# RMSNorms between the blocks of an encoder: token sums on 128x4, one product that spreads the reciprocal root, gate and weight applied at the eviction

## The chip, the cores and the metric

One core of one Trainium2 chip runs the whole program. The metric is device time in microseconds (us) of one execution; the median of three runs is given. All tensors are float32. Large matrix products split both operands into a high and a low part and add three products.

## The reference, cut to what matters

Two request groups of 256 tokens go through two layers of width 1024: a bidirectional RWKV-7 mixer and a gated MLP with a depthwise convolution, then grouped-query attention and another such MLP. Every sub-layer is sandwiched between two RMSNorms, with scale, shift and gate from a conditioning vector:

```python
def _rmsnorm(x, g, eps=NORM_EPS):
    return x * lax.rsqrt(jnp.mean(x * x, axis=-1, keepdims=True) + eps) * g

h = _rmsnorm(x, ng[0]) * (1 + sc_m) + sh_m      # pre-norm
out = mixer(h)
x = x + g_m * _rmsnorm(out, ng[1])              # post-norm
h = _rmsnorm(x, ng[2]) * (1 + sc_f) + sh_f      # pre-norm
f = _conv_ffn(h, w_up, conv_w, conv_b, w_down)
x = x + g_f * _rmsnorm(f, ng[3])                # post-norm
```

So one block's post-norm is followed at once by the next block's pre-norm; there are four post-norms, and three pre-norms besides the very first one.

## The kernel before

The residual `x_res` lies with features on the 128 partitions: 8 tiles (`KT`) of 128 features by 512 tokens. A norm needs a sum over features, that is over partitions and tiles. A product on the tensor engine (PE) with `ones` (every entry 1/1024) gives it: each row of the 128x512 result holds the mean square of every token, already spread over the partitions.

**Post-norm.** The last weight product of a block (`square` for the two output projections, `down_round` for the MLPs) goes tile by tile into PSUM. For each tile the scalar engine (ACT) squares it (line 1112), copies it out (line 1156 or 1196), and makes the high part of the weights two pieces ahead (`high`, line 1144); the gpsimd engine (POOL) makes their low part (`low`, line 2013). The vector engine (DVE) adds the squares into `out_sum` (line 1557). After the last tile PE makes the mean (line 547), ACT takes the root of 128x512 (line 1117), DVE the reciprocal (line 1508). Then, per tile, DVE (`OWN_PRODUCTS`) or POOL (the other five, line 2044) multiplies by it (line 1571), and DVE adds the gated product to `x_res` in two halves, one per sequence (line 1578):

```python
last = V.scalar_tensor_tensor(xs, tmp4[k % NTMP][:, q * SEQ:(q + 1) * SEQ], gs[:, k, q:q + 1], xs,
                              ALU.mult, ALU.add)
```

Here `gs` is gate times weight (line 1504), `tmp4` a ring of four tiles that DVE and POOL share.

**Pre-norm.** As each tile of `x_res` is finished, ACT squares it (line 1104) into one of two buffers, and PE adds it up (line 520). Then come the root (line 1106), the reciprocal (line 1508), `gs` (line 1504), the product (line 1539), scale and shift on ACT (line 1126), the high part on POOL or ACT (lines 2005, 1131), the low part on DVE (line 1517). The first piece of the next block takes them tile by tile. After the layer-1 MLP there is no pre-norm: the result is stored, two tiles to a transfer.

Each engine runs its own instructions in program order, and semaphores tie them together; no planner reorders them. The attention block already takes sums per query head the other way round: line 1029 holds the squares as weights and streams two columns of `ones`, and lines 1434 and 1928 take root and reciprocal on 128x4.

Of the kernel before, what the change touches and what calls it, by code (L numbers as in the profile page):

```python
# [21 lines left out]
ALU = mybir.AluOpType  # L22
# [3 lines left out]
P = 128  # L26
# [10 lines left out]
C = 64  # L37
# [75 lines left out]
def encoder_trunk(nc, xT, cT, params, consts, ada_w, proj_w, lora_a, pair_w, gate_w, sel_w, rw_o, at_kv, at_q, at_o,  # L113
# [7 lines left out]
    with ctx:  # L121
# [16 lines left out]
        warm = sb("warm", [P, 4])  # L138
# [91 lines left out]
        hsum = gm_flat[:, 6 * TOK:7 * TOK]  # L230
        mixb = kb_flat
# [54 lines left out]
        OWN_PRODUCTS = (0, 3, 6)  # L286
# [13 lines left out]
        pair_ada_in, ada_done, gains_in = sem("pair_ada_in"), sem("ada_done"), sem("gains_in")  # L300
# [11 lines left out]
        root, rstd = sem("root"), sem("rstd")  # L312
        scaled, out_scaled = sem("scaled"), sem("out_scaled")
# [23 lines left out]
        tr, tr_in, ident_in, ident_back = sem("tr"), sem("tr_in"), sem("ident_in"), sem("ident_back")  # L337
# [11 lines left out]
        x_back = sem("x_back")  # L349
# [61 lines left out]
        def _(sp):  # L411
# [79 lines left out]
            sp.dma_start(x_res[:], xT).then_inc(x_back, 16)  # L491
# [19 lines left out]
        def _(pe):  # L511
            mm, tp = nc.tensor.matmul, nc.tensor.transpose
            norms = [0]

            def norm_sums():

                base = norms[0] * KT
                for k in range(KT):
                    pe.wait_ge(sq_ready, base + k + 1)
                    mm(ps[:, 0, :], ones, sq2[k % 2], start=(k == 0), stop=(k == KT - 1)).then_inc(sq_used, 1)  # L520
                norms[0] += 1

# [20 lines left out]
            def output_sum():  # L543

                sums[0] += 1
                pe.wait_ge(out_sq_added, 2 + sums[0] * KT)
                mm(ps[:, 7, :], ones, out_sum, start=True, stop=True).then_inc(out_sum_mm, 1)
# [68 lines left out]
            norm_sums()  # L616
# [132 lines left out]
            def first_factors(q):  # L749

                pe.wait_ge(ident_in, q + 1)
                for c in range(NCH):
                    for lo, hi in halves:
                        last = mm(ps[lo:hi, 2, c * C:(c + 1) * C], mt[lo:hi, 0, c, :], ident[lo:hi, lo:hi], start=True, stop=True)
                last.then_inc(mmm[0], 1)
                pe.wait_ge(ident_back, q + 1)
                for c in range(NCH):
                    o = slice(c * C, (c + 1) * C)
                    for lo, hi, a, b in across:
                        swapped = mm(ps[a:b, 5, o], ident[lo:hi, lo:hi], xc[lo:hi, 1, c, :], start=True, stop=True)  # L760
                        last = mm(ps[lo:hi, 3, o], xc[lo:hi, 1, c, :], ident[lo:hi, lo:hi], start=True, stop=True)
                    if c == NCH - 1:
                        swapped.then_inc(side_mm, 1)
                last.then_inc(mmm[1], 1)
# [324 lines left out]
        def _(act):  # L1089
# [5 lines left out]

            def norm_squares():

                base = pres[0] * KT
                for k in range(KT):
                    if base + k >= 2:  # L1100
                        act.wait_ge(sq_used, base + k - 1)
                    if norms[0]:
                        act.wait_ge(scaled_used, (norms[0] - 1) * KT + k + 1)
                    A(sq2[k % 2], x_res[:, k, :], ACT.Square).then_inc(sq_ready, 1)
                act.wait_ge(sq_used, base + KT)
                A(rs, ps[:, 0, :], ACT.Sqrt, bias=ct[:, K_EPS:K_EPS + 1]).then_inc(root, 1)
                norms[0] += 1
                pres[0] += 1
# [5 lines left out]
            def output_root():  # L1114
                outs[0] += 1
                act.wait_ge(out_sum_mm, outs[0])
                A(rs, ps[:, 7, :], ACT.Sqrt, bias=ct[:, K_EPS:K_EPS + 1]).then_inc(root, 1)
                norms[0] += 1
# [33 lines left out]
            def square():  # L1152
                for m in range(KT):
                    used(w.n + m)
                    output_squares(m, m % 2, ps[:, m % NRAW, :])
                    A(mix_out[:, m, :], ps[:, m % NRAW, :], ACT.Copy).then_inc(copied, 1)

                    high(w.n + m + 2, (m + 2) % NRAW, w.slot[(m + 2) % NRAW] + (m + 2) // NRAW)
                w.add(KT)

            def mlp(l, last_mlp):
# [27 lines left out]
                def down_round(i, ahead):  # L1189
                    for s in range(2):  # L1190
                        for h in range(2):
                            n = w.n + NRAW * i + 2 * s + h
                            used(n)
                            if h == 1:
                                output_squares(2 * i + s, s, ps[:, 4 + s, :])
                                A(o_res[:, bass.ds(2 * i + s, 1), :], ps[:, 4 + s:5 + s, :], ACT.Copy).then_inc(copied, 1)
                            r = (2 * s + h + 2) % NRAW
                            if s == 0 or ahead:
                                high(n + 2, r, w.slot[r] + i + s, D if s == 1 and ahead == D else PIECE)
# [8 lines left out]
                with act.Fori(0, KT // 2 - 1) as i:  # L1208
# [285 lines left out]
        def _(dve):  # L1494
# [10 lines left out]

            def inverse_root():
                dve.wait_ge(root, norms[0] + 1)
                return V.reciprocal(rs, rs)  # L1508
# [20 lines left out]
            def pre_norm(l, norm, scale_part, hi=None):  # L1529
                own.wait()  # L1530
                own(inverse_root())
                gains(l, norm, scale_part, True)
                own.wait()
                base = norms[0] * KT
                for k in range(KT):
# [3 lines left out]
                    V.tensor_tensor(tmp4[k % NTMP], x_res[:, k, :], rs, ALU.mult).then_inc(scaled, 1)  # L1539
# [20 lines left out]
            def post_norm(l, norm, gate_part, src):  # L1560

                gains(l, norm, gate_part, False)
                own.wait()
                inverse_root().then_inc(rstd, 1)
# [3 lines left out]
                for k in range(KT):  # L1568
                    if k in OWN_PRODUCTS:
                        dve.wait_ge(scaled_used, base + k - NTMP + 1)  # L1570
                        own(V.tensor_tensor(tmp4[k % NTMP], src[:, k, :], rs, ALU.mult))
                    else:
                        others[0] += 1
                        dve.wait_ge(out_scaled, others[0])
                    for q in range(NSEQ):
                        xs = x_res[:, k, q * SEQ:(q + 1) * SEQ]
                        own.wait()
                        last = V.scalar_tensor_tensor(xs, tmp4[k % NTMP][:, q * SEQ:(q + 1) * SEQ], gs[:, k, q:q + 1], xs,  # L1578
                                                      ALU.mult, ALU.add)
                    last.then_inc(scaled_used, 1)  # L1580
# [44 lines left out]
            own(inverse_root())  # L1625
# [175 lines left out]
            def stage(i):  # L1801
# [3 lines left out]
                if solves:  # L1805
# [8 lines left out]
                    V.tensor_tensor(xc[:, 1], nt[:, 1], eight(ct[:, K_M1 + C:K_M1 + 2 * C]), ALU.mult).then_inc(ident_back, 1)  # L1814
# [81 lines left out]
            for i in range(-1, KT + 1):  # L1896
                stage(i)
            for k in range(KT):
                low_input(o_res[:, k, :], o_lo[:, k, :], o_hi[:, k, :])
            add_output_squares()  # L1900
            biases(ADA * MC, LATE_FIRST * MC)
            dve.wait_ge(x_back, 16)
            post_norm(0, 1, 2, mix_out)
            pre_norm(0, 2, 4, h_hi)
            mlp(0)
            biases(LATE_FIRST * MC, DEPTH * 6 * KT)
            add_output_squares()
            post_norm(0, 3, 5, o_res)
# [69 lines left out]
            heads(3, False)  # L1978
            for k in range(KT):
                low_input(o_res[:, k, :], o_lo[:, k, :], o_hi[:, k, :])  # L1980
            add_output_squares()
            post_norm(1, 1, 2, mix_out)
            pre_norm(1, 2, 4, h_hi)
            mlp(1)
            add_output_squares()
            post_norm(1, 3, 5, o_res)
# [3 lines left out]
        def _(pool):  # L1990
# [64 lines left out]
            def ident(q):  # L2055

                pool.wait_ge(sys_in, q + 1)
# [132 lines left out]
```

## Time and profile before

| | us |
|---|---|
| median of 3 runs (1919.33 to 1922.46) | 1919.57 |
| the profiled execution | 1919.39 |
| its span, first to last instruction | 1917.6 |
| PE busy in the span | 1699.7 (89%) |
| DVE, ACT, POOL busy | 887.2, 729.7, 588.4 |

What lies around the span is thus 1.8 us. A busy PE need not be PE at its peak; the profile also gives the clock that TensorE was granted (PEclk: 1.00 is 2.4 GHz, 0.50 is 1.2 GHz). Idle time of an engine matters only where the next step waits for it.

### The profile page before, as it was taken

What the parts mean: (1) busy time and instruction counts of PE and PEld (TensorE: products, weight loads), DVE (VectorE), ACT (ScalarE), POOL (GpSimd) and SP (SyncE); (2) the same over time, 40 slices, a digit from 0 to 9 for tenths busy, and PEclk for the clock granted to TensorE, in tenths of its full rate; (3) what the DMA queues carried; (4) which work ended last, traced back from release to release, by engine and by line L of the source; (5) the groups of instructions that cost most, each with busy time, mean ns of one, the idle gap of its engine ahead of it and who ended that gap; (6) DMA issues with size and microseconds to landing.
All of it is one profiled execution on the core that took longest, in us unless ns stands there. A gap on an engine that the chain in (4) does not pass through costs nothing.

```text
span 1917.6 us, 45737 instructions
## 1 busy us (share of the span) xinstructions
PE 1699.7 (89%) x20260; PEld 1343.7 (70%) x20260; DVE 887.2 (46%) x1151; ACT 729.7 (38%) x1134; POOL 588.4 (31%) x298
## 2 busy tenths in 40 slices
PE   4999768999899987959999999958979599999995
PEld 1777357887788876727777888836767388888884
DVE  2755555576666743273333440055542644444103
ACT  3422334444344422344433332234653444443221
POOL 0433032222112200333333444433113344444442
PEclk8999889999999998979999999988988799999998
DMA  7231000110111000516654232202111122233321
GB/s 309 87 121 44 28 7 8 48 53 15 48 48 53 28 5 25 198 48 270 235 186 156 91 112 93 90 11 66 33 55 55 33 88 94 92 98 104 106 75 44
DMA packets 43884, 161.13 MB, mean 84 GB/s; under 512 B 3664, under 2 KB 18256, under 8 KB 40912
## 3 DMA queue, kind: packets, MB, share of 16 engines
q1 hardware_dynamic: 43728, 158.75, 23.9%
q8 instruction: 134, 2.20, 0.5%
q14 instruction: 22, 0.18, 0.0%
HBM read 156.64 MB, written 2.10 MB: 83 GB/s over the span
## 4 chain that ended last, share of the span: by engine, by line
PE 84%; DVE 8%; ACT 3%; issue 3%; POOL 1%; DMA 1%; ACTq 0%; DVEq 0%; SPq 0%; POOLq 0%
PE ps L534 15%; PE ps L535 15%; PE ps L536 15%; PE ps L797 3%; PE ps L635 2%; PE ps L636 2%; PE ps L637 2%; PE ps L561 2%; PE ps L835 2%; DVE x_res L1578 2%; PE ps L789 1%; PE ps L815 1%; DVE area L1508 1%; PE ps L776 1%; PE ps L650 1%
## 5 line engine op out<-in xcount | busy, mean ns | idle before, releaser
L2013 POOL TENSOR_TENSOR split_w<-raw_w,split_w 128x1024 fp32r<-128x1024 f32 (+1 forms) x148 | 380.6, 2571 | 725.9 <-ACT split_w L1144 725.9
L535 PE MATMUL ps<-h_lo_pad,split_w 128*128 128x512 f32 x800 | 321.9, 402 | 0.0
L1144 ACT ACTIVATE split_w<-raw_w 128x1024 fp32r<-128x1024 f32 (+1 forms) x148 | 167.2, 1129 | 349.9 <-PE ps L536 349.7
L534 PE MATMUL ps<-h_hi,split_w 128*128 128x512 f32 x704 | 283.6, 403 | 17.0 <-DVE h_lo_pad L1517 16.7
L536 PE MATMUL ps<-h_hi,split_w 128*128 128x512 f32 x704 | 279.8, 397 | 0.0
L534 PE MATMUL ps<-ff_hi,split_w 128*128 128x512 f32 x448 | 179.1, 400 | 8.3 <-DVE h_lo_pad L1517 8.3
L534 PEld LDWEIGHTS ps<-h_hi,split_w 128*128 128x128 f32 x704 | 133.9, 190 | 68.1 <-issue 29.1
L535 PEld LDWEIGHTS ps<-h_lo_pad,split_w 128*128 128x128 f32 x800 | 152.3, 190 | 33.7 <-issue 0.5
L536 PE MATMUL ps<-ff_hi,split_w 128*128 128x512 f32 x448 | 175.9, 393 | 0.0
L1592 DVE SCALAR_TENSOR_TENSOR ffs<-ffs,fcur 128x512 f32<-128x512 f32 x44 | 82.5, 1876 | 176.6 <-ACT ffs L1177 176.6
L1557 DVE TENSOR_TENSOR sx<-sx,ffs 128x512 f32<-128x512 f32 x32 | 22.2, 692 | 290.0 <-ACT ffs L1112 290.0
L536 PEld LDWEIGHTS ps<-h_hi,split_w 128*128 128x128 f32 x704 | 133.3, 189 | 32.0
L535 PE MATMUL ps<-ff_lo,split_w 128*128 128x512 f32 x352 | 136.9, 389 | 0.0
L534 PEld LDWEIGHTS ps<-ff_hi,split_w 128*128 128x128 f32 x448 | 85.1, 190 | 30.4 <-issue 9.2
L536 PEld LDWEIGHTS ps<-ff_hi,split_w 128*128 128x128 f32 x448 | 84.8, 189 | 18.3
L2052 POOL TENSOR_TENSOR split_p<-o_res,split_p 128x1024 fp32r<-128x1024 f32 x24 | 57.9, 2413 | 128.6 <-ACT split_p L1255 128.6
L635 PE MATMUL ps<-x_split,split_p 128*128 128x512 f32 x192 | 77.8, 405 | 18.5 <-DVE x_split L1652 10.1
L1600 DVE TENSOR_TENSOR ffs<-ffs,ps 128x512 f32<-128x512 f32 x44 | 30.3, 688 | 123.6 <-ACT ffs L1181 123.6
L1112 ACT ACTIVATE ffs<-ps 128x512 f32<-128x512 f32 x32 | 19.1, 598 | 166.1 <-PE ps L536 166.1
L636 PE MATMUL ps<-x_split,split_p 128*128 128x512 f32 x192 | 77.1, 402 | 0.0
L637 PE MATMUL ps<-x_split,split_p 128*128 128x512 f32 x192 | 76.9, 400 | 0.0
L535 PEld LDWEIGHTS ps<-ff_lo,split_w 128*128 128x128 f32 x352 | 66.1, 188 | 13.7
(271 smaller groups left out, 3343.4 us busy)
## 6 DMA issues: line engine op xcount, KB each, us to landing
raw_w<-in_ffn_up SPq DMA_DIRECT2D x88, 512.0 KB, 3.6
raw_w<-in_ffn_down SPq DMA_DIRECT2D x32, 704.0 KB, 4.0
late_a<-in_ada_w SPq DMA_DIRECT2D x7, 2048.0 KB, 8.2
late_b<-in_ada_w SPq DMA_DIRECT2D x7, 2048.0 KB, 9.9
o_res<-in_proj_w SPq DMA_DIRECT2D x24, 512.0 KB, 3.6
area<-in_ada_w SPq DMA_DIRECT2D x12, 1024.0 KB, 6.1
area<-in_ada_w SPq DMA_DIRECT2D x4, 2048.0 KB, 21.5
x_res<-in_xT SPq DMA_DIRECT2D x2, 2048.0 KB, 11.6
```

The costliest lines, as they stand in the source:

```text
L534: mm(bank, wh[:, o:o + P], hi[:, t], start=(t == 0), stop=False)
L535: mm(bank, wh[:, o:o + P], lo[:, t], start=False, stop=False)
L536: last = mm(bank, wl[:, o:o + P], hi[:, t], start=False, stop=(t == total - 1))
L561: last = mm(bank[g:g + CG, :], csil[:, k, :], blk[:, k, :], start=(k < NCG), stop=(k >= KT - NCG))
L635: mm(ps[:, m, :], wh[:, o:o + P], xh, start=(k == 0), stop=False)
L636: mm(ps[:, m, :], wh[:, o:o + P], xl, start=False, stop=False)
L637: last = mm(ps[:, m, :], wl[:, o:o + P], xh, start=False, stop=(k == KT - 1))
L797: last = mm(ps[lo:hi, 2 + n, c * C:(c + 1) * C], xc[lo:hi, n, c, :], mt[lo:hi, n, c, :], start=True, stop=True)
L1144: A(split_w[:, r % 2, 0, 0:cols], raw_w[:, r, 0:cols], ACT.Copy).then_inc(w_hi, 1)
L1592: own(V.scalar_tensor_tensor(seqs(conv[s]), u_pad[s][:, :, 0:SEQ], fcur[:, s, 0:1], seqs(conv[s]), ALU.mult, ALU.add))
L2013: G.tensor_tensor(split_w[:, r % 2, 1, 0:cols], raw_w[:, r, 0:cols], split_w[:, r % 2, 0, 0:cols].bitcast(F32), ALU.subtract).then_inc(w_l ...
L2052: G.tensor_tensor(split_p[:, n % 2, 1], raw_p[:, n % NRAW, :], split_p[:, n % 2, 0].bitcast(F32), ALU.subtract).then_inc(proj_lo, 1)
```

## The change

It touches the seven norms after the first. PE now takes the sums with the squares as weights and two columns of `ones` as the moving operand, four products per tile, so that the sums lie with tokens on the partitions (128x4). Root (ACT) and reciprocal (DVE) run on 128x4. DVE then writes them into a 128x512 tile with four diagonals (`diag`), and one product with `ones` on PE (`spread`) gives the 128x512 tile with the value in every partition. The pre-norm's products read it from PSUM; for the post-norm ACT copies it to `rs`, since POOL reads it too. Gate and weight are applied when a block's result is evicted (`gained`: two ACT instructions per tile, in place of one copy), after the squares are taken from PSUM; the post-norm is then a product and a sum per tile. `output_gains` writes gate times weight ahead of the output projection or ahead of the down products; the pre-norm's `gains` stands ahead of its wait for the root. DVE's own products are tiles 0, 1 and 4 instead of 0, 3 and 6. Three semaphores are merged or freed, and the MLP's down loop on ACT is written out in place of a hardware loop, since `gs` is addressed by tile.

```diff
-        warm = sb("warm", [P, 4])
+        warm = sb("warm", [P, 8])
+        roots = warm[:, 4:8]
...
+        diag = hsum
...
-        OWN_PRODUCTS = (0, 3, 6)
+        OWN_PRODUCTS = (0, 1, 4)
...
-            sp.dma_start(x_res[:], xT).then_inc(x_back, 16)
+            sp.dma_start(x_res[:], xT).then_inc(x_in, 16)
...
+            def first_norm_sums():
+                for k in range(KT):
+                    pe.wait_ge(sq_ready, k + 1)
+                    mm(ps[:, 0, :], ones, sq2[k % 2], start=(k == 0), stop=(k == KT - 1)).then_inc(sq_used, 1)
+                norms[0] += 1
+            def token_sums(bank, squares, first, final):
+                for b in range(4):
+                    last = mm(ps[:, bank, 2 * b:2 * b + 2], squares[:, b * P:(b + 1) * P], ones[:, 0:2],
+                              start=(first and b == 0), stop=final, skip_group_check=True)
+                return last
+            def spread(bank):
+                spreads[0] += 1
+                pe.wait_ge(diag_in, spreads[0])
+                mm(ps[:, bank, :], ones, diag, start=True, stop=True).then_inc(spread_mm, 1)
             def norm_sums():
                 base = norms[0] * KT
                 for k in range(KT):
                     pe.wait_ge(sq_ready, base + k + 1)
-                    mm(ps[:, 0, :], ones, sq2[k % 2], start=(k == 0), stop=(k == KT - 1)).then_inc(sq_used, 1)
+                    token_sums(0, sq2[k % 2], k == 0, k == KT - 1).then_inc(sq_used, 1)
                 norms[0] += 1
+                spread(5)
...
                 pe.wait_ge(out_sq_added, 2 + sums[0] * KT)
-                mm(ps[:, 7, :], ones, out_sum, start=True, stop=True).then_inc(out_sum_mm, 1)
+                token_sums(7, out_sum, True, True).then_inc(out_sum_mm, 1)
+                spread(6)
...
+            def token_roots(bank):
+                A(roots, ps[:, bank, 0:8].rearrange("p (b x) -> p b x", x=2)[:, :, 0], ACT.Sqrt,
+                  bias=ct[:, K_EPS:K_EPS + 1]).then_inc(root, 1)
+            def gained(dst, bank, k):
+                act.wait_ge(gains_in, outs[0] + 2)
+                for q in range(NSEQ):
+                    last = A(dst[:, k, q * SEQ:(q + 1) * SEQ], bank[:, q * SEQ:(q + 1) * SEQ], ACT.Identity, scale=gs[:, k, q:q + 1])
+                last.then_inc(copied, 1)
...
                 act.wait_ge(sq_used, base + KT)
-                A(rs, ps[:, 0, :], ACT.Sqrt, bias=ct[:, K_EPS:K_EPS + 1]).then_inc(root, 1)
+                if pres[0]:
+                    token_roots(0)
+                else:
+                    A(rs, ps[:, 0, :], ACT.Sqrt, bias=ct[:, K_EPS:K_EPS + 1]).then_inc(root, 1)
...
                 act.wait_ge(out_sum_mm, outs[0])
-                A(rs, ps[:, 7, :], ACT.Sqrt, bias=ct[:, K_EPS:K_EPS + 1]).then_inc(root, 1)
+                token_roots(7)
+                act.wait_ge(spread_mm, 2 * outs[0] - 1)
+                A(rs, ps[:, 6, :], ACT.Copy).then_inc(rstd, 1)
...
-                    A(mix_out[:, m, :], ps[:, m % NRAW, :], ACT.Copy).then_inc(copied, 1)
+                    gained(mix_out, ps[:, m % NRAW, :], m)
...
-                                A(o_res[:, bass.ds(2 * i + s, 1), :], ps[:, 4 + s:5 + s, :], ACT.Copy).then_inc(copied, 1)
+                                gained(o_res, ps[:, 4 + s, :], 2 * i + s)
...
-                with act.Fori(0, KT // 2 - 1) as i:
+                for i in range(KT // 2 - 1):
                     down_round(i, PIECE)
...
             def inverse_root():
                 dve.wait_ge(root, norms[0] + 1)
-                return V.reciprocal(rs, rs)
+                own.wait()
+                own(V.reciprocal(roots, roots))
+                own.wait()
+                V.scalar_tensor_tensor(diag.rearrange("p (b t) -> p b t", b=4), ident.unsqueeze(1).broadcast_to([P, 4, P]), float(D),
+                                       roots.unsqueeze(2).broadcast_to([P, 4, P]), ALU.mult, ALU.mult).then_inc(diag_in, 1)
+                spreads[0] += 1
+                dve.wait_ge(spread_mm, spreads[0])
+            def output_gains(l, norm, part_):
+                g = pt[:, C_NORM + (4 * l + norm) * KT:C_NORM + (4 * l + norm + 1) * KT].unsqueeze(2).broadcast_to([P, KT, NSEQ])
+                m = mod[:, (6 * l + part_) * KT:(6 * l + part_ + 1) * KT, :]
+                own.wait()
+                V.tensor_tensor(gs[:], m, g, ALU.mult).then_inc(gains_in, 1)
...
             def pre_norm(l, norm, scale_part, hi=None):
-                own.wait()
-                own(inverse_root())
                 gains(l, norm, scale_part, True)
-                own.wait()
+                inverse_root()
...
-                    V.tensor_tensor(tmp4[k % NTMP], x_res[:, k, :], rs, ALU.mult).then_inc(scaled, 1)
+                    V.tensor_tensor(tmp4[k % NTMP], x_res[:, k, :], ps[:, 5, :], ALU.mult).then_inc(scaled, 1)
...
-            def post_norm(l, norm, gate_part, src):
-                gains(l, norm, gate_part, False)
-                own.wait()
-                inverse_root().then_inc(rstd, 1)
+            def post_norm(src):
+                inverse_root()
...
                         own(V.tensor_tensor(tmp4[k % NTMP], src[:, k, :], rs, ALU.mult))
+                        own.wait()
...
-                    for q in range(NSEQ):
-                        xs = x_res[:, k, q * SEQ:(q + 1) * SEQ]
-                        own.wait()
-                        last = V.scalar_tensor_tensor(xs, tmp4[k % NTMP][:, q * SEQ:(q + 1) * SEQ], gs[:, k, q:q + 1], xs,
-                                                      ALU.mult, ALU.add)
-                    last.then_inc(scaled_used, 1)
+                    V.tensor_tensor(x_res[:, k, :], x_res[:, k, :], tmp4[k % NTMP], ALU.add).then_inc(scaled_used, 1)
...
-                    V.tensor_tensor(xc[:, 1], nt[:, 1], eight(ct[:, K_M1 + C:K_M1 + 2 * C]), ALU.mult).then_inc(ident_back, 1)
+                    V.tensor_tensor(xc[:, 1], nt[:, 1], eight(ct[:, K_M1 + C:K_M1 + 2 * C]), ALU.mult).then_inc(sys_in, 1)
...
+            biases(ADA * MC, LATE_FIRST * MC)
+            output_gains(0, 1, 2)
             for k in range(KT):
                 low_input(o_res[:, k, :], o_lo[:, k, :], o_hi[:, k, :])
             add_output_squares()
-            biases(ADA * MC, LATE_FIRST * MC)
-            dve.wait_ge(x_back, 16)
-            post_norm(0, 1, 2, mix_out)
+            dve.wait_ge(x_in, 32)
+            post_norm(mix_out)
             pre_norm(0, 2, 4, h_hi)
             mlp(0)
             biases(LATE_FIRST * MC, DEPTH * 6 * KT)
+            output_gains(0, 3, 5)
             add_output_squares()
-            post_norm(0, 3, 5, o_res)
+            post_norm(o_res)
             pre_norm(1, 0, 1, att_hi)
...
+            output_gains(1, 1, 2)
             for k in range(KT):
                 low_input(o_res[:, k, :], o_lo[:, k, :], o_hi[:, k, :])
...
+            output_gains(1, 3, 5)
             add_output_squares()
-            post_norm(1, 3, 5, o_res)
+            post_norm(o_res)
```

## Rows read from the trace of the kernel before

**Rows 1.** Page, part 4: the chain's shares of the span by engine.
```profile
PE 84%; DVE 8%; ACT 3%; issue 3%; POOL 1%; DMA 1%; ACTq 0%; DVEq 0%; SPq 0%; POOLq 0%
```

**Rows 2.** Windows: three norm stages; start:end, length, busy (count), PEclk, DMA, GB/s.
```profile
816.70:847.00 30.30, 11.24 (x20) 3.50 (x19) 24.13 (x30) 11.17 (x19) 10.58 (x11) 0.75 0.00 0
...
1259.10:1290.00 30.90, 11.36 (x19) 3.43 (x18) 23.76 (x29) 12.29 (x19) 10.44 (x7) 0.76 0.00 0
...
1894.20:1917.60 23.40, 1.17 (x3) 0.30 (x2) 17.53 (x22) 3.06 (x4) 7.48 (x5) 0.62 0.22 90
```

**Rows 3.** Chain that ended last, norm stages: start, length, engine, tile, line.
```profile
823.50 0.70 DVE area L1571
...
1263.28 3.36 DVE area L1508
...
1266.67 0.70 DVE area L1571
...
1280.18 2.00 PE ps L520 x4
...
1282.99 3.36 DVE area L1508
...
1286.37 0.18 DVE gs L1504
...
1286.68 0.70 DVE area L1539
...
1901.05 0.70 DVE area L1571
```

**Rows 4.** Timeline, second norm stage: ACT, POOL, POOL, DVE; start, length, [idle before].
```profile
1261.20 1.28 ACT L1117 ACT_TABLE_LOAD   x1
...
1261.26 2.34 POOL L2013 TENSOR_TENSOR split_w<-raw_w,split_w 128x1024 fp32r<-128x1024 f32 x1 [5.98 <-ACT split_w L1144]
...
1266.71 1.77 POOL L2044 TENSOR_TENSOR area<-o_res,area 128x512 f32<-128x512 f32 x1 [3.12 <-DVE area L1508]
...
1267.40 1.37 DVE L1578 SCALAR_TENSOR_TENSOR x_res<-area,gs,x_res 128x256 f32<-128x256 f32 x1
```

**Rows 5.** One line each: minimum/median/maximum ns, first and last start, form.
```profile
L1578 DVE SCALAR_TENSOR_TENSOR x_res<-area,gs,x_res x64: 470/479/1491, 824.2 to 1914.1; 128x256 f32<-128x256 f32 x64
...
L1595 DVE SCALAR_TENSOR_TENSOR ffs<-ffs,fcur x44: 750/752/753, 862.3 to 1774.3; 128x512 f32<-128x512 f32 x44
...
L1517 DVE TENSOR_TENSOR o_lo<-o_res,o_hi x16: 677/681/2884, 769.8 to 1449.5; 128x512 fp32r<-128x512 f32 x16
...
L1434 ACT ACTIVATE area<-ps,ct x8: 263/263/276, 1335.8 to 1420.1; 128x4 f32<-128x4 f32 x8
...
L1928 DVE RECIPROCAL area<-area x8: 169/171/173, 1338.7 to 1427.6; 128x4 f32<-128x4 f32 x8
...
L1443 ACT ACTIVATE area<-ps,pt x8: 667/668/687, 1325.1 to 1415.1; 128x512 f32<-128x512 f32 x8
```

**Rows 6.** Windows, line 1029 alone: PE busy (count), weight loads, PEclk, DMA, GB/s.
```profile
1330.20:1331.40 1.20, 0.95 (x8) 0.97 (x8) 1.00 0.30 120
1335.40:1337.40 2.00, 1.87 (x8) 1.78 (x8) 0.50 0.54 215
1364.20:1370.90 6.70, 1.71 (x8) 1.96 (x8) 0.50 0.26 78
```

**Rows 7.** Windows, columns as in Rows 2: second norm stage, then an attention stretch.
```profile
1259.20:1265.10 5.90, 1.12 (x2) 0.30 (x2) 2.59 (x3) 3.95 (x5) 2.34 (x1) 1.00 0.00 0
1265.20:1270.90 5.70, 0.00 (x0) 0.00 (x0) 5.63 (x6) 0.63 (x1) 3.83 (x3) 0.50 0.00 0
1270.90:1275.30 4.40, 4.36 (x5) 1.51 (x6) 4.36 (x7) 1.26 (x2) 2.23 (x2) 0.50 0.00 0
1275.40:1282.20 6.80, 5.76 (x12) 1.62 (x10) 4.76 (x9) 3.13 (x5) 1.41 (x1) 1.00 0.00 0
...
1364.20:1370.90 6.70, 6.70 (x21) 5.65 (x20) 0.69 (x1) 1.82 (x4) 0.00 (x0) 0.50 0.26 78
```

More of the change, by code:

```diff
@@ L299, in encoder_trunk @@
         ada_in = [sem(f"ada_in{n}") for n in range(ADA)]
-        pair_ada_in, ada_done, gains_in = sem("pair_ada_in"), sem("ada_done"), sem("gains_in")
+        pair_ada_in, ada_done = sem("pair_ada_in"), sem("ada_done")
         proj_in = [sem(f"proj_in{r}") for r in range(NRAW)]
@@ L312, in encoder_trunk @@
         root, rstd = sem("root"), sem("rstd")
+        diag_in, spread_mm, gains_in = sem("diag_in"), sem("spread_mm"), sem("gains_in")
         scaled, out_scaled = sem("scaled"), sem("out_scaled")
@@ L336, in encoder_trunk @@
         sys, sys_in, gram, gram_in = sem("sys"), sem("sys_in"), sem("gram"), sem("gram_in")
-        tr, tr_in, ident_in, ident_back = sem("tr"), sem("tr_in"), sem("ident_in"), sem("ident_back")
+        tr, tr_in, ident_in = sem("tr"), sem("tr_in"), sem("ident_in")
         side_mm, side_in = sem("side_mm"), sem("side_in")
@@ L513, in _ @@
             norms = [0]
+            spreads = [0]
+            def first_norm_sums():
[12 more added lines that the diff above has]
+                mm(ps[:, bank, :], ones, diag, start=True, stop=True).then_inc(spread_mm, 1)
             def norm_sums():
@@ L615, in _ @@
             ada(0)
-            norm_sums()
+            first_norm_sums()
             for n in range(1, ADA):
@@ L755, in first_factors @@
                 last.then_inc(mmm[0], 1)
-                pe.wait_ge(ident_back, q + 1)
+                pe.wait_ge(sys_in, 2 * q + 2)
                 for c in range(NCH):
@@ L1504, in gains @@
                 own(V.scalar_tensor_tensor(gs[:], m, 1.0 if pre else 0.0, g, ALU.add, ALU.mult))
+            spreads = [0]
             def inverse_root():
                 dve.wait_ge(root, norms[0] + 1)
-                return V.reciprocal(rs, rs)
+                own.wait()
[10 more added lines that the diff above has]
+                V.tensor_tensor(gs[:], m, g, ALU.mult).then_inc(gains_in, 1)
             highs = [0, 0]
@@ L1624, in _ @@
             own.wait()
-            own(inverse_root())
+            dve.wait_ge(root, 1)
+            own(V.reciprocal(rs, rs))
             def normed(k):
@@ L1981, in _ @@
             add_output_squares()
-            post_norm(1, 1, 2, mix_out)
+            post_norm(mix_out)
             pre_norm(1, 2, 4, h_hi)
             mlp(1)
+            output_gains(1, 3, 5)
             add_output_squares()
-            post_norm(1, 3, 5, o_res)
+            post_norm(o_res)
         @block.gpsimd
@@ L2055, in ident @@
             def ident(q):
-                pool.wait_ge(sys_in, q + 1)
+                pool.wait_ge(sys_in, 2 * q + 1)
                 one = ct[:, K_EYE:K_EYE + C].unsqueeze(1).broadcast_to([P, NCH, C])
```

1 line of the change is left out of this document (removed).

## Prediction

> **What bounds the kernel now.** I read the chain of waits by engine first. PE carries 84% of it, DVE 8% [rows 1]: the program is bound by PE's products, and DVE is on the path in a few places only. Windows over the seams between two blocks show them. In three of four stages (the third is like the second) PE, which is else at work without a gap, has some 11 us of work in 30 us; DVE is busy 24 [rows 2]. The chain in order of time shows what those seams consist of [rows 3]. From the last product of the block to the post-norm's first product it takes 6.8 us in stage 1 (816.7 to 823.50), 7.6 in stages 2 and 3 (1259.1 to 1266.67), 6.85 in stage 4 (1894.2 to 1901.05). Post-norm, squares and sums take 15.5 (1266.67 to 1280.18 + 2.00). From there to the pre-norm's first product it is 4.5 (to 1286.68), with another reciprocal of 3.36 in it. So every microsecond saved in these four stages counts in full, and every one added too. The timeline and the single lines give the prices, and windows with PEclk tell at which clock PE works there [rows 4 to 7].
>
> **The change part by part.** Times below count from the end of a block's last product.
>
> *Up to the post-norm's factor.* Squares and their sum stay: about 1.4 us until `out_sum` is whole. The token sums are the eight passes of line 1029: 0.95 at full clock [rows 6], so 2.45; in place of 1.12 for the two passes with 512 columns [rows 7], no gain to speak of. ACT meanwhile evicts with two scaled halves instead of one copy. The nearest row with a scale from memory is 0.67 for 512 columns [rows 5]; half the columns, overlapping, I put at 0.35 each, so 0.7 instead of 0.5 (bounds: no more than now, and twice 0.67). So `high` (1.06) ends near 2.35. In stages 2 to 4 the table load of 1.28 follows [rows 4], then the root on 128x4, 0.26, and the reciprocal, 0.17 instead of 3.36 [rows 3, 5]. `diag` could then start at 3.1 in stage 1 and at 4.2 in stages 2 and 3.
>
> There it meets POOL. `low` starts when `high` ends, near 2.4, and takes 2.34 [rows 4]. While POOL runs, DVE's line 1578 stands: POOL ended at 1266.71 + 1.77 = 1268.48, DVE's 128x256, under way since 1267.40, at 1268.77, 0.29 later [rows 4]; it takes 0.48 otherwise and 1.49 at most [rows 5]. `diag` is the same instruction on 512 columns, 0.75 alone [rows 5]. Behind POOL it ends 0.55 after it: 4.75 + 0.55 = 5.3 in stages 1 to 3, whatever the root saved. The old reciprocal had one operand and ran through.
>
> The Trainium skill, "ScalarE: Activation LUTs", section "What ACT_TABLE_LOAD costs", has a price for the scaled halves: 186 ns, 0.833 ns a column, 93 ns more for a scale from memory, 93 ns less back to back. By an estimate from it a half takes 0.40 us; `low` and with it `diag` would come 0.1 us later, which makes the sum 0.3 larger. No row before shows such a half from PSUM.
>
> Then `spread`, two passes with 512 columns: 1.12 at full clock, and at half clock 0.87 from pass to pass (4.36 / 5), 2.1 with the end of the second [rows 7]. PE has by then been nearly idle for 5 us; the old stage fell to half clock by 1265.2, 6 us after the last product, even with the 512-column sum in between that now goes [rows 7]. I take 2.1 in stages 1 to 3, with 1.12 as the bound, and 1.12 in stage 4, where nothing holds `diag` up. The copy to `rs` is 0.6. The first product starts at 5.3 + 2.1 + 0.6 and three hand-overs, 8.1: **+1.3** in stage 1, **+0.5** in stages 2 and 3. Stage 4: table load done at 2.6, `diag` at 3.95, `spread` at 5.1, 5.85 in all: **-1.0**.
>
> *Product and sum.* Line 1578 has 16 instructions in a norm; they become 8 sums of 128x512. But DVE's products and sums read two operands in SBUF, and such an instruction stands behind POOL as well: line 1517, 0.68 alone, took 2.88 once [rows 5]. So DVE and POOL go on taking turns: a POOL product ends 1.12 after the DVE instruction before it (1266.67 + 0.70 to 1268.48 [rows 3, 4]), a DVE one of 512 columns 0.55 after POOL's. In order: product 0 ends at 0.7, POOL's 2 at 1.8, sum 0 at 2.35, POOL's 3 at 3.5, product 1 at 4.0, sum 1 at 4.75, sum 2 at 5.35, POOL's 5 at 6.5, sum 3 at 7.0, POOL's 6 at 8.15, product 4 at 8.7, POOL's 7 at 9.8, sums 4 to 7 at 10.35 to 12.2. Now it is 13.5 (1901.05 to the last of line 1578 at 1914.1 + 0.47 [rows 3, 5]). In stage 4 the stores follow: **-1.3**.
>
> *The pre-norm's sums.* In stages 1 to 3 the sums on PE follow instead. Before, five passes of 512 columns were enough to bring the clock back up at 1275.4, in the middle of the post-norm [rows 7]. The new ones stream 2 columns a pass. In the attention block PE was busy for 6.7 us without a gap, with eight such passes among 256-column ones, and the clock stayed at half all that time [rows 7]. So I take half clock for all eight sums: 1.71 each behind other work, 1.87 alone [rows 6]. Tile 0's square is there at 3.1, tile 1's at 5.5 (sum 1 and 0.7 for the square); from then on PE is behind: 5.5 + 7 x 1.71 + 0.2 = 17.7 against 15.5: **+2.2**. At full clock it would be 0.95 each, and the last DVE sum would rule: 14.8.
>
> *From the sums to the pre-norm's product.* Root 0.26, reciprocal 0.17, `diag` 0.75 (POOL is idle), `spread` 2.1, five hand-overs of 0.05: 3.5 against 4.5: **-1.0**. `gains` costs nothing ahead of the root: DVE waits for PE there; uncovered it is 0.3 (1286.37 to 1286.68 [rows 3]). What follows is paced by ACT's affines, not by the product.
>
> *Two starts.* `output_gains` stands ahead of the low parts on which the output projections start, with `biases` too in layer 0: one and two small DVE instructions at up to 0.3 [rows 3], so 0 to 0.9; I take 0.65 in all. Ahead of the down products it hides behind whole weight pieces. The merged semaphores change no order, and the written-out loop adds none on the path.
>
> **Sum.** Stage 1: 1.3 + 2.2 - 1.0 = 2.5. Stages 2 and 3: 0.5 + 2.2 - 1.0 = 1.7 each. Stage 4: -2.3. Starts: 0.65. In all +4.25 on the profiled 1919.39 (span 1917.6 and 1.8 around it): 1923.6. The profiled execution is 0.2 below the median of the runs shown. With the spreads of stages 1 to 3 at full clock it is +1.3; with all small bounds against it, +6.5.
>
> **The rivals.**
>
> *The clock comes up during the sums* (ends on the other side). PE works on sums for 12 us almost without a gap. If that lifts the clock near the fourth sum, the sums end at 14.8 and the last spread takes 1.12: 2.9 + 1.0 less in each of three stages, 4.25 - 11.6 = -7.4: 1912. A rise before the seventh sum is enough to make a stage gain. Against it: the attention stretch [rows 7]; for it: that stretch is one, and has no eight sums in a row. The Trainium skill, "TensorE: Matmul & The Clock Gate", Part 1, ties the full clock to sustained matmul activity and excepts no narrow matmul; by that rule the time is the 1912 of this rival. The attention stretch does not agree with it. Chance 0.18.
>
> *The sums do not run on from tile to tile.* Each tile waits for its own square; if the loads are not pulled ahead over that wait, a tile costs 1.87 and a hand-over of 0.1 instead of 1.71, seven times, three stages: 5.5 more, 1929. The 1.71 was read where the operands were ready. Chance 0.14.
>
> *Plain sums do not stand behind POOL.* Then POOL's five products end at 7.5 and DVE at 8.3, stage 4 gains 3.9 more and each other stage 1.6: 1915. Line 1517's 2.88 speaks against it. Chance 0.04.
>
> **How the numbers follow.** The forecast has 0.62; its own range is 1920.5 to 1926, from the bounds. About 0.2% (3.8 us) is what a measurement of this kernel can tell from no change; the forecast lies on that edge, so 0.34 of it is slower and 0.28 same. Slower: 0.34 + 0.14, and the tail, 0.5. Faster: 0.16 of the first rival and 0.04. Same: 0.3. The range reaches to the first rival and nearly to the second: 1911 to 1928.
>
> **What would show it.** Right: in stages 1 to 3 `diag` takes 1 to 2 us and ends 0.55 after `low`; PEclk stays at half from the spread to the next block's first piece; the passes of the tile sums lie 0.21 us apart; the sums end near 17.7 us after the post-norm's first product. Wrong: PEclk at 1.00 in the sums, passes 0.11 apart, a spread of 1.1 in the pre-norm, or sums of 0.7 on DVE beside a running POOL.

## The result, and the profile after

The changed kernel takes 1926.27 us (median of 17 runs, 1921.38 to 1933.09), the kernel before, run beside it, 1919.67 (17 runs): a ratio of 1.0033, 95% interval 1.0025 to 1.0042, which is 6.3 us slower (4.8 to 8.1). The forecast was 1923.6, +4.25 on the profiled execution before.

The chain of waits by engine, beside [rows 1]: PE's share rose by two points, DVE's fell by two.

```profile
PE 86%; DVE 6%; ACT 4%; issue 2%; POOL 1%; DMA 1%; ACTq 0%; SPq 0%; DVEq 0%; POOLq 0%
```

Windows of stages 1, 2 and 4, from the end of a block's last product to the next block's first, or to the end. They answer to [rows 2], and the columns are the same: 33.1 us instead of 30.1 and 30.9, and 22.1 instead of 23.4. In stages 1 and 2 PE has 19 us of work instead of 11, at a mean clock of 0.54 and 0.57 instead of 0.75, and DVE 18 to 19 instead of 24.

```profile
816.30:849.40 33.10, 19.18 (x77) 15.85 (x77) 18.92 (x22) 11.08 (x21) 11.01 (x11) 0.54 0.00 0
1261.50:1294.60 33.10, 19.17 (x78) 15.81 (x77) 17.82 (x22) 12.33 (x21) 10.88 (x7) 0.57 0.00 0
1903.90:1926.00 22.10, 3.13 (x11) 1.47 (x10) 13.67 (x14) 3.47 (x6) 7.91 (x5) 0.59 0.24 95
```

Stage by stage, measured from product to product, the four take 33.07, 33.08, 33.08 and 22.12 us; before it was 30.13, 30.92, 30.93 and 23.37. The differences, 2.94 + 2.16 + 2.15 - 1.25 = 6.0, and 0.4 for the two starts (below) make 6.4, and the ratio says 6.3. The two profiled executions lie further apart, 1927.84 and 1919.39, 8.45 us: in the changed kernel's a stretch of the attention block was 2.9 us longer, and what is left of the span 0.8 shorter. That stretch is taken up behind the rivals, below.

The chain in order of time through stage 2 (start, length, what) names the pieces. It answers to [rows 3].

```profile
1263.85 1.28 ACT L1124
...
1265.14 0.27 ACT warm L1124
...
1265.44 0.19 DVE warm L1553
...
1265.65 1.16 DVE area L1555
...
1266.85 2.09 PE ps L537 x2
...
1268.96 0.60 ACT area L1160
...
1269.65 1.80 DVE area L1624
...
1271.48 1.64 DVE x_res L1629
...
1273.89 13.96 PE ps L529 x64
...
1287.87 0.27 ACT warm L1124
...
1288.38 0.70 DVE area L1555
...
1289.12 2.09 PE ps L537 x2
...
1291.23 0.70 DVE area L1594
```

The long reciprocals of 3.36 are gone. In their place stand two spreads of 2.09 (line 537), a `diag` of 1.16 that takes 0.70 where nothing disturbs it, and one block of 13.96 us: the 64 passes of the tile sums. Windows of the same stage, cut where the clock changes and where the sums begin and end, say why it is so long:

```profile
1261.52:1266.06 4.54, 1.06 (x9) 0.97 (x8) 1.28 (x3) 3.82 (x6) 2.15 (x1) 1.00 0.00 0
1266.06:1273.88 7.82, 2.07 (x2) 0.50 (x2) 4.90 (x5) 1.23 (x2) 3.12 (x3) 0.50 0.00 0
1273.88:1287.83 13.95, 13.94 (x64) 13.80 (x64) 8.04 (x9) 4.41 (x7) 5.00 (x3) 0.50 0.00 1
1287.83:1294.60 6.77, 2.08 (x3) 0.54 (x3) 3.60 (x7) 2.88 (x6) 0.61 (x1) 0.50 0.00 0
```

PE is busy for 13.94 of 13.95 us, and the granted clock is 0.50 all the time. In [rows 7] the clock was back at 1.00 after five passes of 512 columns, at 1275.4, 16 us after the block's last product; that moment falls among the sums here, and it stayed at 0.50.

### The profile page after: what moved, and what is told of

Its sections match the earlier page's. It is cut to its first block, busy times and chain, and to the rows that moved or that the text cites. A ratio compares the mean times of both kernels' runs of the same rounds, so it can differ in the third digit from the quotient of the medians.

```text
span 1926.0 us, 46029 instructions
## 1 busy us (share of the span) xinstructions
PE 1727.5 (90%) x20442; PEld 1384.3 (72%) x20442; DVE 864.0 (45%) x1126; ACT 736.6 (38%) x1170; POOL 589.3 (31%) x298
## 3 DMA queue, kind: packets, MB, share of 16 engines
q1 hardware_dynamic: 43728, 158.75, 23.4%
## 4 chain that ended last, share of the span: by engine, by line
PE 86%; DVE 6%; ACT 4%; issue 2%; POOL 1%; DMA 1%; ACTq 0%; SPq 0%; DVEq 0%; POOLq 0%
PE ps L559 15%; PE ps L560 15%; PE ps L561 15%; PE ps L823 3%; PE ps L661 2%; PE ps L662 2%; PE ps L663 2%; PE ps L587 2%; PE ps L529 2%; PE ps L861 2%; PE ps L815 1%; PE ps L841 1%; PE ps L802 1%; PE ps L676 1%; PE ps L1071 1%
## 5 line engine op out<-in xcount | busy, mean ns | idle before, releaser
L560 PEld LDWEIGHTS ps<-h_lo_pad,split_w 128*128 128x128 f32 x800 | 152.1, 190 | 33.7 <-issue 0.5
```

The source lines that it names most:

```text
L560: mm(bank, wh[:, o:o + P], lo[:, t], start=False, stop=False)
```

## The experiments

All are edits of the changed kernel. The table gives the time that was expected (the range, where one was given), the ratio to the kernel before, which ran beside it on the same chip, that ratio times 1919.6, and the length of the four stages in the profiled execution (good to 0.01 us). A ratio of 0.9990 is 1.9 us less than before; differences in us between kernels are taken from the ratios. e1 came out slower than its range, and e6 and e9 half a microsecond above theirs; e11 had no range.

| run | expected (us) | ratio [95%] | times 1919.6 | stages 1, 2, 3, 4 (us) |
|---|---|---|---|---|
| before |  | 1 | 1919.6 | 30.13, 30.92, 30.93, 23.37 |
| changed | 1911 to 1928 | 1.0033 [1.0025, 1.0042] | 1925.9 | 33.07, 33.08, 33.08, 22.12 |
| e1 | 1906 to 1915 | 1.0075 [1.0061, 1.0089] | 1934.0 | 34.93, 34.90, 36.10, 21.59 |
| e2 | 1917.5 to 1921 | 0.9992 [0.9978, 1.0005] | 1918.1 | 30.72, 30.72, 30.71, 22.13 |
| e3 | 1923.5 to 1926.5 | 1.0021 [1.0011, 1.0031] | 1923.6 | 31.68, 32.65, 32.65, 22.14 |
| e4 | 1916, or 1918 to 1919 | 0.9985 [0.9975, 0.9994] | 1916.7 | 29.31, 30.30, 30.29, 22.15 |
| e5 | 1920 to 1923 | 1.0005 [0.9994, 1.0016] | 1920.6 | 31.78, 30.73, 31.77, 21.16 |
| e6 | 1911.5 to 1916 | 0.9984 [0.9974, 0.9993] | 1916.5 | 29.69, 29.68, 29.67, 22.13 |
| e7 | 1912 to 1916 | 0.9967 [0.9957, 0.9978] | 1913.3 | 28.55, 29.24, 29.37, 22.06 |
| e8 | 1907 to 1913 | 0.9955 [0.9940, 0.9971] | 1911.0 | 28.17, 28.30, 28.39, 21.18 |
| e9 | 1914.5 to 1919 | 0.9999 [0.9989, 1.0008] | 1919.4 | 30.89, 30.96, 30.90, 20.53 |
| e10 | 1896 to 1902 | 0.9905 [0.9890, 0.9919] | 1901.4 | 25.89, 25.04, 25.99, 20.34 |
| e11 | 1897.6 | 0.9899 [0.9884, 0.9913] | 1900.2 | 24.99, 25.47, 25.99, 20.26 |
| e12 | 1904.5 to 1909.5 | 0.9941 [0.9928, 0.9954] | 1908.3 | 26.95, 28.00, 27.92, 20.60 |

**Undoing one part at a time (e2, e3, e4).**

e2 takes the pre-norm's factor back: sums of 512 columns, root and reciprocal on 128x512, no spread (cut to the sums):

```diff
-                    token_sums(0, sq2[k % 2], k == 0, k == KT - 1).then_inc(sq_used, 1)
+                    mm(ps[:, 0, :], ones, sq2[k % 2], start=(k == 0), stop=(k == KT - 1)).then_inc(sq_used, 1)
                 norms[0] += 1
-                spread(5)
...
```

> Only the pre-norm's part is undone: its sums are again products of 512 columns, with the root and the reciprocal on 128x512 and no spread; the post-norm's new factor, the gains at the eviction and product and sum stay. Theory: the sums end 3.4 us earlier in stages 1 to 3 (near 14.8 after the first product), the long reciprocal gives 1.1 back: 2.3 less in each of three stages, 1919.3 (1917.5 to 1921). Rival (what the change lost lies in the post-norm's factor and the starts, not in the sums): 1925 or more.

Measured: 0.9992, which is 7.9 us under the changed kernel. Windows of stage 2, before and after the clock's rise at 1278.34:

```profile
1264.70:1278.30 13.60, 7.08 (x8) 2.54 (x9) 10.46 (x10) 3.23 (x6) 8.25 (x6) 0.50 0.00 0
1278.40:1285.00 6.60, 4.91 (x11) 1.46 (x9) 3.13 (x6) 3.18 (x5) 0.52 (x1) 1.00 0.00 0
```

The clock comes up while the 512-column passes run, and the last sum ends 15.0 us after the first product (1269.05 to 1284.07) instead of 18.2.

e3 takes the post-norm's factor back in the same way (cut to the sum):

```diff
-                token_sums(7, out_sum, True, True).then_inc(out_sum_mm, 1)
-                spread(6)
+                mm(ps[:, 7, :], ones, out_sum, start=True, stop=True).then_inc(out_sum_mm, 1)
...
```

> Only the post-norm's factor is undone: one product of 512 columns for the token sums, root and reciprocal on 128x512, no diag, spread and copy; gains at the eviction, product and sum, and the new pre-norm stay. Theory (diag waits for POOL's low part, the spread runs at half clock): the first product comes 0.9 us earlier in stage 1 and 0.3 in stages 2 and 3, no gain or 0.5 loss in stage 4; tile sums still at half clock: 1925 (1923.5 to 1926.5). Rival (the new factor costs as much as the sums): 1921 or less.

Measured: 1.0021, 2.3 us under the changed kernel; the stages are 1.39, 0.43 and 0.43 shorter, the fourth is the same.

e4 takes both back, and keeps the gains at the eviction and product and sum (the edits of e2 and e3 together).

> Both factors are undone, only the gains at the eviction and product and sum remain of the change (with the two small instructions ahead of the low parts). Theory (terms add): DVE's stretch of products and sums 1.3 shorter in each of four stages, first product 0.2 later than before, starts 0.65: about 1916 if the attention block's longer tail in the changed kernel was chance, 1918 to 1919 if it belongs to the code; in either case faster than both kernels. Rival (product and sum give nothing, since DVE and POOL still take turns): 1920 or more.

Measured: 0.9985, 2.9 us faster than before and 9.2 faster than the changed kernel. So that part of the change pays, and both new factors cost: 7.9 the pre-norm's, 2.3 the post-norm's (their sum, 10.2, is 9.2 within the intervals). DVE's stretch of products and sums is 12.19 us in e4 instead of 13.52. Stage 4 gets 1.2 of that; in stages 1 to 3 PE's sums then end last, 14.99 us after the first product instead of 15.49, so that only 0.5 comes through there, and 0.3 more since `gains` stands ahead of the root.

**The clock (e1).** Dead products of constants keep PE at work where it waits:

```diff
                     token_sums(0, sq2[k % 2], k == 0, k == KT - 1).then_inc(sq_used, 1)
+                    busy(7, 1 if k < KT - 1 else 0, TOK // 2)
...
+            def busy(bank, n, cols=TOK):
+
+                for _ in range(n):
+                    mm(ps[:, bank, 0:cols], ones, ct[:, K_RES:K_RES + cols], start=True, stop=True)
...
                 token_sums(7, out_sum, True, True).then_inc(out_sum_mm, 1)
+                busy(6, (3, 3, 3, 1)[sums[0] - 1])
                 spread(6)
+                busy(7, 5 if sums[0] < 4 else 0)
```

> The changed kernel with dead products on PE (512 constant columns into a free PSUM bank): three before the spread (one in stage 4), five after it, and one of 256 columns behind each tile's sum. They only keep PE busy while it would wait. Theory (the tile sums cost because they run at half clock): PEclk 1.00 through stages 1 to 3, passes of the sums 0.11 apart, the last sum near 15 us after the post-norm's first product instead of 18.2, both spreads near 1.1 instead of 2.1; about 5 us less in each of stages 1 to 3, up to 1 us more or less in stage 4: 1911 (1906 to 1915). Rival (the number of passes and their waits cost, the clock does not): the dead products only add to PE's work, 1926 to 1932.

Measured: 1.0075, slower than both expectations. Windows of stage 2: up to the sums, the first sums, and the rest.

```profile
1264.40:1275.70 11.30, 9.15 (x26) 4.15 (x26) 6.11 (x7) 5.00 (x8) 5.29 (x3) 1.00 0.01 1
1275.70:1279.10 3.40, 3.31 (x26) 3.12 (x26) 3.40 (x4) 1.65 (x4) 2.67 (x2) 1.00 0.00 0
1279.20:1292.50 13.30, 13.29 (x53) 12.25 (x52) 4.64 (x6) 2.64 (x5) 2.23 (x2) 0.50 0.00 0
```

In stages 1 and 2 the dead products did hold the clock at 1.00 up to the sums; the spread took 1.13 there and the first product came 7.2 us after the block's last instead of 8.1, so a spread at half clock costs 0.9 more. (In stage 3 the clock was at 0.50 for 3.4 us around the spread.) Two tiles' passes then lay 0.11 apart. But in the third tile, with PE busy 3.31 of the 3.40 us before, the clock fell to 0.50 and stayed there to the end of the sums, and so it did in the third tile of stages 1 and 3. From then on the 256-column products only added work, 1.0 us from tile to tile. So neither theory of this run holds as written: the clock fell while PE was at work on sums and dead products, not while it waited, and the run says nothing on what the sums would cost at full clock to their end. That is what e6 was made for.

**Fewer passes (e6).** The squares are written as fp32r and the sums are fp32r products. In that type a number is rounded and a product of PE is one pass; a float32 product is two (here 32 passes for the eight tiles, and 64 in the changed kernel):

```diff
...
-                    token_sums(0, sq2[k % 2], k == 0, k == KT - 1).then_inc(sq_used, 1)
+                    token_sums(0, sq_r[:, k % 2], k == 0, k == KT - 1, ones_r).then_inc(sq_used, 1)
...
-                    A(sq2[k % 2], x_res[:, k, :], ACT.Square).then_inc(sq_ready, 1)
+                    A(sq_r[:, k % 2] if pres[0] else sq2[k % 2], x_res[:, k, :], ACT.Square).then_inc(sq_ready, 1)
...
```

> The changed kernel with the pre-norm's squares written as fp32r and the tile sums as fp32r products: four passes for a tile instead of eight, everything else as it is (the sums are of squares rounded to fp32r). Theory (eight passes of 0.21 us at half clock are what makes PE the last in the post-norm): the clock stays at half, passes stay 0.21 apart, but a tile takes 0.85 instead of 1.71, less than DVE's pace, so the last sum ends near 14 us after the first product instead of 18.2: 4.2 less in each of stages 1 to 3, 1913.7 where the kernel before has 1919.6 (1911.5 to 1916). Rival (a tile's wait or hand-over sets the pace, not its passes): 1923 or more.

Measured: 0.9984, 9.4 us under the changed kernel. A window over the sums of stage 2, the sums' line alone (PE, weight loads, clock):

```profile
1269.20:1279.80 10.60, 7.49 (x32) 7.15 (x32) 0.50 0.00 0
```

Half the passes, still at half clock, and PE waits for DVE: the sums end 14.8 us after the first product (1265.00 to 1279.79). Eight passes a tile at half clock were the cost, and no hand-over. It is 0.8 less than the 4.2 expected a stage, since DVE's last four sums come 0.60 apart and a tile takes PE 0.85.

**`diag` and POOL (e5, e7, e8).** The last weight piece's high part goes behind the copy of the factor, its low part behind the post-norm's last sum:

```diff
                 A(rs, ps[:, 6, :], ACT.Copy).then_inc(rstd, 1)
                 norms[0] += 1
+                if outs[0] < 4:
+                    high(w.n + 1, 1, w.slot[1])
...
-                for m in range(KT):
+                for m in range(KT - 1):
                     low(w.n + m + 2, (m + 2) % NRAW)
...
                 norms[0] += 1
+                if posts[0] < 4:
+                    pool.wait_ge(scaled_used, norms[0] * KT)
+                    low(w.n + 1, 1)
```

> The changed kernel, but the last weight piece's high part of each block (stages 1 to 3) is made behind the copy of the spread factor, and its low part on POOL behind the post-norm's last sum, so that no POOL work runs while diag is built. Theory (diag stood behind POOL's low part): diag takes 0.75 instead of 1.15, and the first post-norm product comes near 6 us after the block's last product in stage 1 and near 7 in stages 2 and 3, instead of 8.1: 4.3 us less in all, about 2 above the kernel before (1922 where that is 1919.6; 1920 to 1923). Rival (diag's start and duration are its own, or the late low part collides with the sums): no gain, 1925 or more.

Measured: 1.0005, 5.4 us under the changed kernel. The timeline of stage 2 (start, length, [idle before]); first `low` and `diag` in the changed kernel, where `diag` ends 0.55 after `low`:

```profile
1263.91 2.34 POOL L2067 TENSOR_TENSOR split_w<-raw_w,split_w 128x1024 fp32r<-128x1024 f32 x1 [6.22 <-ACT split_w L1187]
...
1265.65 1.15 DVE L1555 SCALAR_TENSOR_TENSOR area<-ct,warm 128x512 f32<-128x512 f32 x1
```

and then e5, where the block's last product ended at 1257.39:

```profile
1258.77 1.28 ACT L1124 ACT_TABLE_LOAD   x1
...
1260.58 0.69 DVE L1558 SCALAR_TENSOR_TENSOR area<-ct,warm 128x512 f32<-128x512 f32 x1
...
1261.32 1.12 PE L537 MATMUL ps<-area,ct 128*128 128x512 f32 x2 [1.46 <-DVE area L1558]
...
1263.17 1.80 DVE L1627 TENSOR_TENSOR area<-o_res,area 128x512 f32<-128x512 f32 x1 [1.90 <-ACT area L1160]
```

With no POOL work beside it `diag` takes 0.69, and the first product comes 5.8 us after the block's last, where it was 8.1. Here the spread also came before the clock fell (1262.71); in stages 1 and 3 it did not, and they gained 1.3 where stage 2 gained 2.4. Stage 4, which the edit leaves alone, was 0.96 shorter as well, for the same reason (below), so not all of the 5.4 is `diag`'s.

> The late low part together with the pre-norm's old sums, root and reciprocal (512-column products). Theory (terms add): the old pre-norm alone stood 1.5 us under the kernel before, and the late low part gives 4.3: about 1913.8 where the kernel before has 1919.6 (1912 to 1916). Rival (what diag gains is lost again, for the last low part then runs beside the sums): 1917 or more.

e7 joins the edits of e2 and e5: 0.9967, 6.3 us under the kernel before; the sum of the parts is 6.9.

> The late low part and the four-pass sums together, both new factors kept. Theory (terms add): 12.6 and 4.3 less than the changed kernel: about 1909.5 where the kernel before has 1919.6 (1907 to 1913). Rival (one of the two is hidden behind the other): 1913 or more.

e8 joins those of e5 and e6: 0.9955, 8.6 us under it, where 10 were expected.

**DVE alone (e9 to e12).** POOL makes none of the post-norm's products:

```diff
-        OWN_PRODUCTS = (0, 1, 4)
+        OWN_PRODUCTS = tuple(range(KT))
```

> The changed kernel, but DVE makes all eight products of the post-norm itself and POOL none. Theory (DVE and POOL take turns, so POOL's products cost DVE more than they spare it): sixteen DVE instructions at 0.60 from start to start end 9.7 us after the first product instead of 12.2: 2.5 less in stage 4; in stages 1 to 3 the tile sums at half clock then rule, 2.0 + 8 x 1.71 + 0.2 = 15.8 instead of 18.2, 2.4 less each. In all 9.7 less: 1916.5 where the kernel before has 1919.6 (1914.5 to 1919). Rival (POOL's five products run beside DVE's sums and are worth their 0.6 each): 3 us more in each stage, 1930 or more.

Measured: 0.9999, 6.5 us under the changed kernel. The lines of product and sum, minimum, median and maximum ns; first the changed kernel:

```profile
L1629 DVE TENSOR_TENSOR x_res<-x_res,area x32: 677/688/1758, 826.2 to 1922.2; 128x512 f32<-128x512 f32 x32
...
L1624 DVE TENSOR_TENSOR area<-o_res,area x6: 679/1750/1795, 1269.6 to 1917.7; 128x512 f32<-128x512 f32 x6
```

and with all products on DVE:

```profile
L1629 DVE TENSOR_TENSOR x_res<-x_res,area x32: 691/692/694, 824.1 to 1910.8; 128x512 f32<-128x512 f32 x32
...
L1624 DVE TENSOR_TENSOR area<-o_res,area x16: 682/684/693, 1266.5 to 1910.1; 128x512 f32<-128x512 f32 x16
```

Beside POOL's products DVE's take 1.75; alone, sixteen instructions of 0.69 end 10.7 us after the first began (1266.48 to 1277.19), where eleven beside POOL took 12.2. It is 1.0 more than expected, since a sum starts only when its own product is done: 1.33 a pair instead of 1.21. In stages 1 to 3 the sums then rule: they end 16.0 after the first product instead of 18.2.

> Three edits on the changed kernel: the late low part, the four-pass sums in fp32r, and all products of the post-norm on DVE. Theory (terms add once the sums need only 0.85 a tile): the two former stood 8.6 under the kernel before; the sums now end near 11.4 after the first product instead of 14.8 in stages 1 to 3, and stage 4 is 2.5 shorter: 12.7 less, 1898.3 where the kernel before has 1919.6 (1896 to 1902). Rival (another engine, ACT's squares or PE, takes over at once): 1905 or more.

e10 joins the edits of e5, e6 and e9: 0.9905, 18.2 us faster than the kernel before. Its windows of stages 1, 2 and 4:

```profile
820.30:846.20 25.90, 13.34 (x45) 9.45 (x45) 15.70 (x27) 11.06 (x21) 3.09 (x6) 0.56 0.00 0
1258.30:1283.40 25.10, 12.43 (x46) 9.24 (x45) 15.69 (x27) 12.33 (x22) 2.96 (x2) 0.61 0.00 0
1884.10:1904.40 20.30, 2.94 (x10) 1.28 (x10) 12.00 (x19) 3.47 (x6) 0.00 (x0) 0.60 0.26 104
```

PE now waits for DVE at every tile, and the sums end 12.5 us after the first product, still at half clock.

> As the run with late low part, four-pass sums and all products on DVE, but the biases and the gains of the output norms behind the low parts on which the output projections start. Theory: 0.65 less over both attention-side blocks, in the trace the first low part follows the last scan or head instruction without the two small instructions: 1897.6 where the kernel before has 1919.6; by time alone hardly to be told from the run without it. Rival (the gains come too late for the first eviction): 1 us or more above it.

e11: 0.9899, not to be told from e10 by time. In the trace the first low part follows the instruction ahead of it by 0.61 us, as before, instead of 0.93 in layer 0 and 0.69 in layer 1.

> Of the change only the gains at the eviction and product and sum are kept (both factors as before, 512-column sums, long reciprocals), and DVE makes all products. Theory: against the same without the DVE products (2.9 under the kernel before) 2.5 less in each of four stages: 1906.7 where the kernel before has 1919.6 (1904.5 to 1909.5). Then the new factors, once diag is free of POOL and the sums take four passes, are worth some 8 us against the old ones. Rival (the 512-column sums at half clock rule when DVE gets faster): 1911 or more.

e12 is e4 with the edit of e9: 0.9941, against 0.9905 of e10. Once `diag` is free of POOL and the sums take four passes (of squares rounded to fp32r), the new factors are worth about 7 us; as they were written they cost 9. The sums themselves have little part in it: in e12, with 512 columns, they end 12.6 us after the first product, in e10 12.5. What pays is the root and reciprocal on 128x4: the first product comes 0.1, 1.9 and 1.0 us earlier in stages 1 to 3 (in stage 2 the spread came before the clock fell), and from the sums to the pre-norm's product it takes 3.41 instead of 4.22.

## Why the prediction was right, and where it was short

The sign was right and the time lies within the range of 1911 to 1928, though 0.3 above the forecast's own, 1920.5 to 1926. Of the mechanisms, POOL's hold on `diag`, the taking of turns and the half clock of the sums were right; the clock of stage 4's spread was not. The sum was 2.1 too small.

- *Up to the first product, stages 1 to 3.* Forecast 8.1 us with `diag` ending 0.55 after POOL's low part. Measured 8.12 (816.29 to 824.415) and 8.13; in stage 1 `diag` took 2.21 and ended 0.547 after it. The scaled halves, put at 0.35 each, were 0.357 from start to start. Shown by e5.
- *The same in stage 4.* Forecast 5.85, measured 6.78. `diag` ended at 3.93 as forecast (3.95); the failed step is the spread's "1.12 in stage 4, where nothing holds `diag` up". The clock fell 3.86 us after the last product, just ahead of it, and it took 2.07: +0.95. In e5 the clock fell later, 5.12 us after the last product, and stage 4 was 0.96 shorter with no edit in it; in e8 it was the same. In the runs the fall came between 2.0 and 6.2 us after a block's last product (later still in e1, in stages 1 and 2), and nothing here says what sets it, so which price a spread pays is in part chance.
- *Product and sum.* Forecast 12.2, measured 12.2 (1910.68 to 1922.89), and e4 shows the gain by itself: its stages are 0.8, 0.6, 0.6 and 1.2 shorter than before. The order was not quite the listed one: POOL had the first turn, so the first sum ended at 3.46 instead of 2.35; from product 1 on (4.06, listed 4.0) the listing held.
- *The sums.* Forecast at half clock throughout, 1.71 a tile, ending 17.7 after the first product; measured at half clock, 0.2134 from pass to pass, 1.707 a tile, ending 18.18. The mis-sized term is "from then on PE is behind: 5.5 + 7 x 1.71 + 0.2". The sums began at 4.24 instead of 3.1, for POOL's first turn, and PE waits once more, 0.11 us, for tile 4, whose sum ends 10.4 after the first product (the listing had 10.35): with its square and four tiles that is 11.2 + 4 x 1.71 + 0.14 = 18.2. In e3 tile 1 came at 5.54, as forecast, and the sums still ended at 18.16, after a wait for tile 4. Three stages, +1.4.
- *From the sums to the pre-norm's product.* Forecast 3.5, measured 3.40: -0.3 in all.
- *Two starts.* Forecast 0.65, measured 0.33 + 0.08: -0.24.

4.25 + 0.95 + 1.4 - 0.3 - 0.24 = 6.1 of the 6.4 from stages and starts; stage 4's end with the stores is 0.1 longer, and the rest is rounding in the first term.

The rivals: the clock did not come up during the sums; the tiles do run on from one to the next (1.707, no hand-over), although the time alone, halfway to that rival's 1929, would have allowed it; plain sums do stand behind POOL (1.63 to 1.75 beside it, 0.69 alone, e9).

One thing stays open. The end of the attention block, from its last dense product to the output projection, took 32.1 us in the profile before and 35.0 after. In the experiments it was 33.7 to 33.8 (e1 to e4, e9 to e12) or 35.0 (e5 to e8). The instructions in it are the same but for the one that writes the gains, and moving that out changed it by 0.06 (33.76 in e10, 33.70 in e11). The three lengths go with the time at half clock in the stretch: 13.7 us of the 32.1, 16.3 to 16.7 of the 33.7 to 33.8, 20.2 to 20.4 of the 35.0. What sets where the clock falls in it was not tried, and with one trace of each kernel it is not shown that the change has no part in it: no kernel made from the changed one had the 32.1. The times speak for chance and do not prove it: the stages and starts alone give the 6.4, and e4, expected at about 1916 if the longer stretch was chance and at 1918 to 1919 if it belonged to the code, came out at 1916.7 (1914.8 to 1918.4).

## What to carry to other kernels

Turning a sum over partitions into products with two columns saves root and reciprocal, but on this path it put 64 passes at half clock where the clock had come up under 512-column passes; price such passes at the lower clock, and halve their number first, where sums of squares rounded to fp32r will do. Before work is shared between DVE and POOL, time DVE alone on all of it. A short instruction that everything waits for must not start beside a long POOL instruction: move the long one behind it.

## What the runs showed of the hardware

- A PE at work without a gap neither regained nor kept the full clock. Tile sums ran 13.94 of 13.95 us at 0.50 in the changed kernel, and in e1 the clock fell from 1.00 to 0.50 within such sums; in e2 it rose from 0.50 to 1.00 during the 512-column sums. The Trainium skill, "TensorE: Matmul & The Clock Gate", Part 1, ties the full clock to sustained matmul activity; these rows do not agree with it.
- POOL's and DVE's instructions with two operands in SBUF took turns, and eleven DVE instructions beside five of POOL took longer (12.2 us) than sixteen without (10.7). When both woke on the same copy, POOL began 0.012 us earlier (1269.636 and 1269.648), and DVE's product took 1.80 instead of 0.69. The Trainium skill, "SBUF — State Buffer", "Who interferes with whom", says that a DVE instruction with two inputs in SBUF contends with a GpSimd instruction that reads SBUF, that the shared pair of ports is an exclusive lock, and that the order of issue decides who blocks; the traces agree (1.80 behind POOL, 0.69 in e9).
